# Four edits to a hybrid decoder step: the skip term moves to GpSimd, one level of an input map moves behind scan 2, scans read PSUM, and TensorE gets dense fillers at the key norm

**Trace summary.** How to read it: one execution, slowest core, us unless ns; L and a number is a source line. 1 busy time by engine, 2 the same in 40 slices (tenths; PEclk the granted TensorE clock), 3 DMA queues, 4 the chain that set the end, 5 groups by cost and what they waited for, 6 DMA issues and landing times. The chain is left out here.

```text
span 578.5 us, 14369 instructions; the slowest of 8 cores (567.9 to 578.5 us)
## 1 busy us (share of the span) xinstructions
PE 512.9 (89%) x6256; PEld 469.6 (81%) x6256; DVE 255.0 (44%) x721; ACT 157.6 (27%) x415; POOL 112.2 (19%) x228
## 2 busy tenths in 40 slices
PE   0197769999999999999999999999999997787995
PEld 0045557789999999999999999998757987786995
DVE  6999997670004333233333223234363143232432
ACT  0925233541023311111111114221156231121241
POOL 1699999200000011111111000000000000000000
PEclk9998888999999999999999999999999887777787
DMA  8942000007999999965555455442750899989001
GB/s 180 306 156 28 2 2 3 2 3 192 332 342 272 332 326 346 352 261 190 181 212 197 173 213 199 167 176 99 248 170 1 280 316 333 327 314 333 3 3 27
DMA packets 20506, 109.89 MB, mean 190 GB/s; under 512 B 4700, under 2 KB 7465, under 8 KB 8154
## 3 DMA queue, kind: packets, MB, share of 16 engines
q1 hardware_dynamic: 18204, 107.80, 55.4%
q10 hardware_dynamic: 2240, 1.18, 1.5%
HBM read 107.63 MB, written 1.60 MB: 189 GB/s over the span
## 5 line engine op out<-in xcount | busy, mean ns | idle before, releaser
L698 PE MATMUL BK<-Z,W 128*128 128x200 f32 x1088 | 187.1, 333 | 1.4 <-DMA W<-wall 0.8
L698 PEld LDWEIGHTS BK<-Z,W 128*128 128x128 f32 x1088 | 184.1, 190 | 2.2 <-DMA W<-wall 1.1
L1112 ACT ACTIVATE CB<-EB,CP 128x202 f32<-128x202 f32 (+1 forms) x88 | 39.4, 494 | 210.4 <-DVE EB L1508 210.4
L698 PE MATMUL BK<-AB,W 128*64 128x70 f32 (+1 forms) x1056 | 90.9, 277 | 3.5 <-issue 3.2
L698 PEld LDWEIGHTS BK<-AB,W 128*64 128x64 f32 (+1 forms) x1056 | 88.1, 170 | 4.0 <-issue 3.9
L1507 DVE TENSOR_TENSOR EB<-BK,RSTD 128x392 f32<-128x392 f32 (+1 forms) x44 | 19.0, 432 | 137.3 <-PE BK L698 137.3
L698 PE MATMUL BK<-XG,W 128*64 128x70 f32 x1664 | 69.3, 255 | 10.7 <-issue 10.7
L698 PEld LDWEIGHTS BK<-XG,W 128*64 128x64 f32 x1664 | 67.0, 165 | 12.6 <-issue 12.4
L1221 DVE SCALAR_TENSOR_TENSOR CB<-EB,CP,CB 128x202 f32<-128x202 f32 (+1 forms) x176 | 58.2, 376 | 26.5 <-ACT CB L1112 25.2
L506 POOL TENSOR_SCALAR TAILS<-EB 128x8 f32<-128x8 f32 x44 | 8.9, 203 | 297.2 <-DVE EB L1508 297.2
L539 PE MATMUL BK<-UZ 128*128 128x512 f32 x24 | 12.8, 699 | 26.1 <-DMA UZ<-uz 26.1
(11 more groups left out here) (241 smaller groups left out, 594.2 us busy)
## 6 DMA issues: line engine op xcount, KB each, us to landing
W<-wall SPq DMA_DIRECT2D x94, 1024.0 KB, 9.1
XS<-xs SPq DMA_DIRECT2D x2, 1040.0 KB
UZ<-uz SPq DMA_DIRECT2D x1, 2080.0 KB, 21.4
HX<-hx SPq DMA_DIRECT2D x1, 832.0 KB, 24.7
BIAS<-bias_rows SPq DMA_DIRECT2D x4, 194.0 KB
BC<-bmat SPq DMA_DIRECT2D x1, 512.0 KB, 5.5
CC<-cmat SPq DMA_DIRECT2D x1, 512.0 KB, 22.2
PT<-pt SPq DMA_DIRECT2D x1, 400.0 KB, 14.7
```

Source lines behind the costliest of these rows:

```text
L698: last = mm(BK[c:c + n, bank, at0:at0 + nt], w[:, c:c + n], x, start=start, stop=stop, skip_group_check=True)
L1112: A(CB[:, s_, u, v, 0:np_ + 6], EB[:, s_, u, v, 2:np_ + 8], ACT.Identity, bias=CP[:, l, 0, ch:ch + 1], scale=CP[:, l, 3, ch:ch + 1]).then_ ...
```

**Starting point.**

- median of 3 runs: 585.36 us (582.82 to 586.79)
- profiled execution, its own time: 580.69 us
- its span on the slowest core (core 3): 578.5 us
- spans of cores 0 to 7: 567.9, 572.1, 577.0, 578.5, 573.4, 569.0, 569.4, 572.8 us
- mean granted TensorE clock, cores 0 to 7: 0.965, 0.968, 0.933, 0.937, 0.970, 0.967, 0.970, 0.971
- GELU of the eighth piece starts, cores 0 to 7: 126.55, 131.22, 130.58, 131.3, 127.77, 127.62, 130.71, 131.57 us
- core 3 busy: PE, DVE, ACT, POOL: 512.9, 255.0, 157.6, 112.2 us

**Computes.**

```python
xn = rmsnorm(h, g_mix)                       # 512 positions x 1024
bu = einsum('nlgc,gpc->nlgp', xn, b_bar)     # complex inputs of the states
h_t = a * h_{t-1} + bu_t                     # complex scan over positions
y = real(einsum('nlgp,gcp->nlgc', h, c)) + d_skip * xn
z = gelu(y); gl = z @ w_glu + b_glu          # GLU, residual
h = h + conv_ffn(rmsnorm(h)); h = h + (p @ w_ple_in) * sigmoid(rmsnorm(h) @ w_ple_gate)
s = rmsnorm(h, g_kv)                         # shared keys and values
k = rmsnorm(s @ w_k, k_norm); v = s @ w_v; q = rmsnorm(xn1 @ w_q, q_norm)
# sliding-window attention with bias and sinks, then conv_ffn and embedding again
```

**Change tried.**

- The skip term DG (the product of `ssm_d` and `g_mix`, spread over a diagonal) is computed on GpSimd ahead of the token scaling instead of on VectorE in the middle of the output map.
- The last doubling level of the input map of the third quarter runs on VectorE behind scan 2 instead of ahead of scan 0. Its powers are copied from SBUF to PSUM bank 4 at that point, since PSUM bank 5 is then in use.
- ScalarE copies KK from PSUM bank 4 to a tile KKS in SBUF after the first expansion. Bank 4 then holds V for scans 1 and 2 and the scan result of scan 3, and for scans 0 to 3 the product T2 stays in PSUM to the end.
- For f = 4 the transposes of PC move: piece 12 goes ahead of `inside(4)` and piece 13 ahead of the turned addition.
- At the key norm, the sum of the last squares goes behind the bias-row products and one dense product; three more dense products follow, and two warm products are gone.

```diff
+        gs_at = ssm.at
         GS = ssm("GS", [P, PAIRS, CG])
+        KKS = nc.alloc_sbuf_tensor_at("KKS", [P, 512], F32, offset=gs_at)
...
+            pool.wait_ge(sem("vec_in"), 16)
+            pool.wait_ge(sem("const_in"), 16)
+            chain.link(G.tensor_tensor(DGV[:], VEC[:, V_D:V_D + KC], VEC[:, V_GMIX:V_GMIX + KC], ALU.mult))
+            G.tensor_tensor(DG[:], CON[:, C_MSK:C_MSK + CG].unsqueeze(1).to_broadcast([P, KC, CG]),
+                            DGV[:].unsqueeze(2).to_broadcast([P, KC, CG]), ALU.mult).then_inc(sem("dg_ready"), 1)
             pool.wait_ge(sem("uz_rstd"), 1)
...
-                if f == 0:
-
-                    pe.wait_ge(sem("pc_ready"), 2)
...
-                if f in LATE and f % 2:
+                if f in LATE[1:]:
                     turn_b(2 * f + 4)
                 inside(f)
                 if f in LATE:
-                    turn_b(2 * f + 4 + f % 2)
+                    turn_b(2 * f + 4 + (f > LATE[0]))
                 add_turned(f)
-                if f in LATE and f % 2 == 0:
+                if f == LATE[0]:
                     turn_b(2 * f + 5)
...
+            def dense(n, name, bank):
+
+                w = weights(name)
+                for i in range(n):
+                    mm(BK[:, bank, :], w[:, P * i:P * i + P], w[:, 512:1024], start=True, stop=True)
...
-            for b in range(4):
+            for b in range(3):
                 norm_sums(2, b, 1, NT0)
...
-            warm(2)
+            dense(1, ("wk",), 3)
+            norm_sums(2, 3, 1, NT0)
+            dense(3, ("wk",), 3)
...
-                src = KK[:, P * (f % 4):P * (f % 4) + P].rearrange("p (t c) -> p t c", c=CG)
+                src = (KKS if 1 <= f < KC // 2 else KK)[:, P * (f % 4):P * (f % 4) + P].rearrange("p (t c) -> p t c", c=CG)
+                if f == 1:
+                    act.wait_ge(sem("kk_saved"), 1)
                 for b in range(CH):
                     last = A(KBD[:, f % 2, :, b, :], src, ACT.Copy, scale=CON[:, C_KM + b:C_KM + b + 1])
                 last.then_inc(sem("kbd_ready"), 1)
+                if f == 0:
+
+                    copy(KKS[:], KK).then_inc(sem("kk_saved"), 1)
...
-                power = PA[:, row:row + 2]
+                power = PA[:, row:row + 2, pairs]
+                if pairs is third:
+                    power = BK[:, 4, 0:16].rearrange("p (r q) -> p r q", r=2)
...
-                    dve.wait_ge(sem("vec_in"), 16)
-                    link(T(DGV[:], VEC[:, V_D:V_D + KC], VEC[:, V_GMIX:V_GMIX + KC], M_))
-                    dve.wait_ge(sem("const_in"), 16)
-                    T(DG[:], CON[:, C_MSK:C_MSK + CG].unsqueeze(1).to_broadcast([P, KC, CG]),
-                      DGV[:].unsqueeze(2).to_broadcast([P, KC, CG]), M_).then_inc(sem("dg_ready"), 1)
...
-                if f < LATE[0] + 1:
-                    t2 = hs = BK[:, 7, :].rearrange("p (r q c) -> p r q c", r=2, q=FQ)
-                else:
-                    t2, hs = T2, T1
+                bank = 7 if f <= LATE[0] else 4
+                t2, hs, v = T2, T1, V
+                if f < KC // 2:
+                    t2 = hs = BK[:, bank, :].rearrange("p (r q c) -> p r q c", r=2, q=FQ)
+                if f in (1, 2):
+
+                    dve.wait_ge(sem("kk_saved"), 1)
+                    v = BK[:, 4, :].rearrange("p (r q c) -> p r q c", r=2, q=FQ)
...
-                T(V[:, 0], T1[:, 0], t2[:, 1], A_)
-                link(T(V[:, 1], T1[:, 1], t2[:, 0], S_))
+                T(v[:, 0], T1[:, 0], t2[:, 1], A_)
+                link(T(v[:, 1], T1[:, 1], t2[:, 0], S_))
...
-                        V[:, r].rearrange("p q c -> p (q c)"), 0.0, M_, A_)
+                        v[:, r].rearrange("p q c -> p (q c)"), 0.0, M_, A_)
...
-                link(T(T2[:, :, :, last0:NB], hs[:, :, :, last0:NB], ew[1], M_))
+                link(T(t2[:, :, :, last0:NB], hs[:, :, :, last0:NB], ew[1], M_))
...
             dve.wait_ge(sem("bt_done"), TURNED)
-            inputs_map(third, 2).then_inc(sem("pc_ready"), 1)
-            dve.wait_ge(sem("pc_ready"), 2)
             for f in range(KC):
                 scan(f)
+                if f == LATE[0]:
+
+                    link(cp(BK[:, 4, 0:16].rearrange("p (r q) -> p r q", r=2), PR[:, A4_RE:A4_RE + 2, third]))
+                    inputs_map(third, 2).then_inc(sem("pc_ready"), 1)
+                    dve.wait_ge(sem("pc_ready"), 2)
```

More of the change, by code:

```diff
@@ L1359, in times_power @@
                     for k in range(2):
-                        last = T(te[k], src[k], power[:, o ^ k, pairs].unsqueeze(2).to_broadcast([P, nq, n]), M_)
+                        last = T(te[k], src[k], power[:, o ^ k, :].unsqueeze(2).to_broadcast([P, nq, n]), M_)
                     link(last)
@@ L1400, in _ @@
                     nc.vector.reciprocal(SQ[:, 0, 0, :], SQ[:, 0, 0, :]).then_inc(sem("hx_rstd"), 1)
-                    dve.wait_ge(sem("vec_in"), 16)
-                    link(T(DGV[:], VEC[:, V_D:V_D + KC], VEC[:, V_GMIX:V_GMIX + KC], M_))
-                    dve.wait_ge(sem("const_in"), 16)
-                    T(DG[:], CON[:, C_MSK:C_MSK + CG].unsqueeze(1).to_broadcast([P, KC, CG]),
-                      DGV[:].unsqueeze(2).to_broadcast([P, KC, CG]), M_).then_inc(sem("dg_ready"), 1)
             times_power(6, first, outs_at(4, 1), outs_at(8, 1), CG, conj=True).then_inc(sem("ca_ready"), 1)
             dve.wait_ge(sem("ca_ready"), 1)
+            dve.wait_ge(sem("vec_in"), 16)
             link(TS(VEC[:, V_QN:V_QN + 1], VEC[:, V_QN:V_QN + 1], HD ** -0.5, None, M_))
@@ L1435, in scan @@
                         hs[:, r].rearrange("p q c -> p (q c)"), DEC[:, FQ * f:FQ * f + FQ, :].rearrange("p q c -> p (q c)"),
-                        V[:, r].rearrange("p q c -> p (q c)"), 0.0, M_, A_)
+                        v[:, r].rearrange("p q c -> p (q c)"), 0.0, M_, A_)
                 link(last)
                 T(V[:, :, :, last0:NB], hs[:, :, :, last0:NB], ew[0], M_)
-                link(T(T2[:, :, :, last0:NB], hs[:, :, :, last0:NB], ew[1], M_))
+                link(T(t2[:, :, :, last0:NB], hs[:, :, :, last0:NB], ew[1], M_))
                 if f >= 2:
                     dve.wait_ge(sem("ztk_ready"), f - 1)
-                T(HSV[:, f % 2, 0, :, 1:NY + 1], V[:, 0, :, last0:NB], T2[:, 1, :, last0:NB], S_)
-                T(HSV[:, f % 2, 1, :, 1:NY + 1], V[:, 1, :, last0:NB], T2[:, 0, :, last0:NB], A_).then_inc(sem("h_ready"), 1)
+                T(HSV[:, f % 2, 0, :, 1:NY + 1], V[:, 0, :, last0:NB], t2[:, 1, :, last0:NB], S_)
+                T(HSV[:, f % 2, 1, :, 1:NY + 1], V[:, 1, :, last0:NB], t2[:, 0, :, last0:NB], A_).then_inc(sem("h_ready"), 1)
                 dve.wait_ge(sem("h_ready"), f + 1)
             dve.wait_ge(sem("bt_done"), TURNED)
-            inputs_map(third, 2).then_inc(sem("pc_ready"), 1)
-            dve.wait_ge(sem("pc_ready"), 2)
             for f in range(KC):
                 scan(f)
+                if f == LATE[0]:
+                    link(cp(BK[:, 4, 0:16].rearrange("p (r q) -> p r q", r=2), PR[:, A4_RE:A4_RE + 2, third]))
+                    inputs_map(third, 2).then_inc(sem("pc_ready"), 1)
+                    dve.wait_ge(sem("pc_ready"), 2)
             dve.wait_ge(sem("vsm_done"), KC)
```

**Estimate beforehand.** Ahead of the GLU, VectorE was taken to set the pace up to scan 2, then TensorE, with GpSimd's piece 12 holding back gain. 585.4 - 4 (scan stage) + 0.5 (key norm) gave about 582 us; predicted 581.8 us, range 577.5 to 586.0.

**After the run.** Faster: a run takes 1.6% less time than it did.

| | before | after |
|---|---|---|
| median of 20 runs each | 586.56 us | 577.24 us |
| ratio, 95% interval | | 0.9842 (0.9821 to 0.9862) |
| profiled execution, its own time | 580.69 us | 584.91 us |
| its spans, cores 0 to 5 | 567.9, 572.1, 577.0, 578.5, 573.4, 569.0 us | 573.4, 568.7, 575.2, 573.9, 567.1, 570.2 us |
| eighth GELU starts, cores 0 to 5 | 126.55, 131.22, 130.58, 131.3, 127.77, 127.62 us | 128.02, 129.89, 127.06, 127.86, 127.74, 129.62 us |

The change is 1.6% faster. Medians here are over all runs, while ratios leave out those in which the cores of one die (cores 0 to 3, or 4 to 7) were held at a lower clock and ran longer than the others (5 of the 20 after the change); the profiled execution after is one of these, with cores 6 and 7 at 0.81 from 40 to 190 us, so the traces are compared on cores 0 to 5.

A forecast was written before the change was run, and what follows sets the result against it.

The forecast's parts named there:

- 4 us gained in the scan stage ahead of the GLU: Stage up to the eighth GELU: faster scans and less TensorE waiting, held back by GpSimd, gain 4 us on the slowest core.
- 0.5 us lost at the key norm: Key norm: projection starts about 1 us later at full clock, half-clock cores may gain 2 us; taken as 0.5 us loss.
- a change within 1%: Whole kernel: time within 1% of before, chance 0.73; faster by over 1% 0.20, slower 0.07.
- the prediction's local arithmetic: Key norm: last square sum waits about 1.8 us, projection about 1 us later at full clock; half-clock cores may gain 2 us.
- the scans no longer wait for GpSimd: Scan 1: with V in PSUM, its two scan instructions fall from 4.72 us to nearly 1.27 us while GpSimd works.
- TensorE's arrival at the outputs of scan 4: Scan stage, core 3: f = 4 is reached about 7 to 10 us sooner.
- the gain is held up at piece 12: PC's piece 12 needs GpSimd, ending at 104.97 us before; turned at about 105.5, a stall may cost 2 to 3 us.
- the skip term costs GpSimd about 1 us, given back by less contention: GpSimd's chain ahead of piece 12: DG adds about 1 us, less contention gives as much back.

**Why the prediction was wrong: the key norm was priced as a local matter.**

The prediction was 581.8 us (577.5 to 586.0 us), from 4 us gained in the scan stage ahead of the GLU and 0.5 us lost at the key norm, and it called a change within 1% likeliest. The kernel took 577.24 us against 586.56 us (0.9842 of before), below the range. The main cause of the gain is the key norm, worth 8.3 us by itself on the chip where it was timed: with TensorE's gaps there filled, no core fell to a granted clock of 0.81 right behind it, and at most one of eight fell to 0.50 at it; with the gaps left in and only the scans changed all eight had done both.

**The step that failed: the key norm, put down as a loss of 0.5 us.** With the key norm alone changed (last square sum behind the bias rows, four dense products, weights against weights, instead of two warm ones, ones against constants) the kernel took 579.24 us against 587.51 us, ratio 0.9858: 8.3 us less. With all but the key norm changed it took 585.11 us, ratio 0.9952: 2.8 us less. The two sum to 11.1 us and the whole change measured 9.3 us; with an interval of about 1.2 us on each of the three, they agree.

On the profiled execution before, the prediction's local arithmetic holds: the norm's root comes 1.67 us later (261.72 us behind the eighth GELU instead of 260.05 us), cores that were at full clock pay 0.97 us up to the reciprocal of the keys' norm (280.39 us instead of 279.42 us), and cores that had dipped to 0.50 gain 2.3 us. What it left out is the clock from the value projection on. In the kernel with the old key norm and the new scans, all eight cores dipped to 0.50, fell to a granted clock of 0.81 at 398 to 401 us and were held there through attention and most of the second FFN; reciprocal to end took 167.9 to 171.4 us. With the key norm alone changed no core was at 0.81 before about 450 us, only a pair of cores after that, and the same part took 159.3 to 167.6 us. Between these two kernels the mean over the eight cores is 2.9 us up to the reciprocal (283.5 against 280.7 us behind the eighth GELU) and 7.8 us behind it (169.8 against 162.0 us). The time is that of the slowest core, though (core 7 in both, 583.0 against 576.9 us), and there it is 4.6 us ahead of the reciprocal and 2.8 us behind it, since with the norm changed core 7 is one of the pair at 0.81 from about 450 us. So in these two traces the slowest core lost more by the dip and the slower projections at the norm than behind them; the value projection alone took 8.3 to 8.6 us instead of 7.07 us.

No trace of the kernel before shows the early fall; that it had it on this chip is read from its mean clocks. In the runs compared there, 28 of 40 core spans of the kernel before had a mean clock of 0.935 or less, with a mean span of 583.0 us against 572.1 us for the rest; with the old norm and the new scans it was 22 of 32, with the key norm alone changed 2 of 32, and for the full change, in the runs of the result, 0 of 120. (The line is drawn by hand: a core that falls only at about 450 us has 0.933 to 0.942 in the traces before, after and with the norm alone changed.) As the slowest core sets the time, one such core is enough, and the kernel before had one in each of these runs.

The Trainium skill's page "TensorE: Matmul & The Clock Gate", section "Seeing it yourself", names a third clock state of 13/16, a peak-current limit that takes a die when three of its cores run dense matmuls. Level and steadiness agree with this case (0.81 in each stretch). Extent and entry don't: the traces here show it on one pair of cores alone, 2 and 3 or 6 and 7, while the other pair of the same die is not held at it, and from 200 to 360 us all eight cores had TensorE busy without a break and stood at 1.00.

**Why it wasn't seen ahead.** The profiled execution of before took 580.69 us, while the median was 585.36 us: it was one in which no core was held at 0.81 from the key norm on. Its cores 2 and 3, at a mean clock of 0.933 and 0.937 with 167 us from reciprocal to end, against 158 to 163 us for the others, showed the state from about 453 us, and I took that for scatter. The gap of 5 us between profile and median was the sign that something was missing from the page.

**Right in kind, sized too large: 4 us from the scan stage.** The stage alone gave 2.8 us. What was forecast ahead of it came about. It was forecast that with V, the scan's input, in PSUM the scans no longer wait for GpSimd: scan 1's two scan instructions went from 4.72 to 1.27 us while GpSimd was busy, though they still read DEC from SBUF. This agrees with the Trainium skill's page "SBUF — State Buffer", section "SBUF: two separate sides", by which a VectorE operation with two SBUF inputs and a GpSimd operation that reads SBUF lock each other out. TensorE's arrival at the outputs of scan 4 was forecast 7 to 10 us earlier and was 9.7 us earlier on core 3.

**Right: the gain is held up at piece 12,** the first piece of the input map for TensorE to transpose that waits for GpSimd's half of the work. GpSimd's last product ended at 105.3 us on core 3 (104.97 us before), TensorE waited 4.7 to 7.7 us for it on cores 0 to 5, and the inside part behind the wait ran at a granted clock of 0.50 and took 4.00 us instead of 2.12 us. With GpSimd's last level left out (zeros stand for it) the eighth GELU came at 118.5 to 120.3 us instead of 127 to 130 us and the kernel took 570.0 us, 0.970 of before against 0.984: about 8 us are held back by GpSimd's chain.

**Right, if a little high: the skip term costs GpSimd about 1 us, given back by less contention.** Its two operations take 0.20 and 0.40 us there, and GpSimd's chain ends 0.3 us later than before.

**What stays open.** Why a core falls to 0.81 after the key norm is argued, not shown. On one chip, a kernel with the old key norm (gap of 1.00 us ahead of the last sum) and one with the new order but two warm products (gap of 1.14 us ahead of the projection) both fell on all eight cores; with the gaps filled by dense products no core did before about 440 us. A gap followed by a stretch of full-width matmuls on all cores at once fits, as a step of the load. But a gap and a dip are not enough: the profiled execution before had both on three cores, and a kernel on a second chip had both on six, and none of these cores was at 0.81 before 450 us. Whether filling with products of ones would do as well was tried only on the second chip, where the kernel before itself (582.62 us) shows no sign of the early fall in its clocks. There it took 579.40 us, 0.9950 of before, while the old order with two dense products and the gap unfilled took 579.07 us, 0.9930: filling the gap gained nothing there. So the size of the gain may depend on the chip; the full change itself was not timed on the second one.

**What to carry to other kernels.**

Compare the profiled execution's own time with the median before using its page as the sum: if it lies some us below, what costs the difference isn't in the trace (here 580.69 us, below even the fastest of the 20 runs, 582.82 us). Try filling a short wait of TensorE ahead of a long dense stretch on all cores even where the filler delays the chain by a microsecond, since on one chip here the clock of the next 50 us and more hung on it; and time it on more than one chip, as on a second one it gained nothing. When one engine's stage gets faster, look for the other engine's semaphore that comes next (here GpSimd's late map), because the wait for it costs its own length and then the half clock behind it.

**What the runs showed of the hardware that was not expected.**

- A granted clock of 0.81 that holds for 50 to 160 us but for dips, neither of the two levels 0.50 and 1.00. In it, the 32 instructions of the value projection took 8.09 to 8.58 us on the 16 cores of two traces; on the 48 cores of the six other traces, at 1.00, it was 7.07 us.
- It comes on one pair of cores (2 and 3, or 6 and 7), on four cores (2 to 5), or on all eight. On one chip, whether it came early depended on a few us of work at the key norm: mean clock 0.924 to 0.929 on all eight cores with the old norm and the new scans, 0.971 to 0.975 on six and 0.937 and 0.942 on two with only the norm changed.
- It doesn't come from load alone: from 200 to 360 us TensorE was busy without a break on all eight cores, at 1.00, in every trace.
- With GpSimd's last level left out, all eight cores fell to 0.81 at 440 to 444 us, and the kernel was still the fastest of all.
- Two chips gave 587.51 and 582.62 us for the same kernel before. On the second no core of it had a mean clock of 0.935 or less in the runs compared.
